# Embedding steps handed on chunk by chunk, and a last norm whose root is applied to the rows

**Profile.** The page is one execution under the profiler, slowest core; times in us unless marked ns, Lnnn a source line. Parts: engine busy times, 40 slices in busy tenths (PEclk is TensorE's granted clock), DMA queues, the critical chain, the costliest instruction groups (busy, mean ns, idle before and its releaser), DMA issues.

```text
span 1539.0 us, 23297 instructions
## 1 busy us (share of the span) xinstructions
PE 1405.3 (91%) x9593; PEld 1123.2 (73%) x9593; DVE 916.2 (60%) x1482; ACT 670.7 (44%) x995; POOL 126.1 (8%) x142
## 2 busy tenths in 40 slices
PE   5798689799999999999997899998899998999995
PEld 2775449444444478888997788888788887888884
DVE  3524323532223278876878788765788767788653
ACT  2432342111111255554477455554455555555542
POOL 1001121011111110001000100010100014000001
PEclk7888768799999999999998999999899999999997
DMA  7440365699999655555623455454355454455520
GB/s 291 161 164 28 140 282 212 265 407 413 407 397 386 273 219 192 192 179 204 267 83 110 151 199 198 165 198 166 123 193 194 164 216 148 164 196 200 186 100 28
DMA packets 48749, 317.79 MB, mean 206 GB/s; under 512 B 9923, under 2 KB 9924, under 8 KB 11396
## 3 DMA queue, kind: packets, MB, share of 16 engines
q1 hardware_dynamic: 42464, 307.12, 52.6%
q0 software_dynamic: 4704, 4.58, 1.0%
q10 hardware_dynamic: 1476, 4.61, 0.8%
HBM read 359.26 MB, written 1.05 MB: 234 GB/s over the span
## 4 chain that ended last, share of the span: by engine, by line
PE 78%; DVE 8%; ACT 6%; DMA 5%; issue 2%; POOL 1%; ACTq 0%; POOLq 0%; DVEq 0%; SPq 0%
PE psum L511 32%; PE psum L512 16%; PE psum L911 7%; DMA arena<-in_experts_gate_up,index_i 3%; PE psum L484 3%; PE psum L485 3%; PE psum L486 3%; DVE w_lo L1655 2%; PE psum L943 2%; PE psum L702 2%; PE psum L893 2%; DMA raw<-in_stream 1%; PE psum L581 1%; ACT w_hi L1186 1%; PE psum L956 1%
## 5 line engine op out<-in xcount | busy, mean ns | idle before, releaser
L511 PE MATMUL psum<-a_both,w_hi 128*128 128x512 f32 x1408 | 503.8, 402 | 9.8 <-DVE a_both L1702 9.8
L1655 DVE TENSOR_TENSOR w_lo<-raw,w_hi 128x2048 fp32r<-128x2048 f32 x168 | 381.9, 2286 | 128.4 <-ACT w_hi L1186 128.4
L512 PE MATMUL psum<-a_both,w_lo 128*128 128x256 f32 x1408 | 397.6, 282 | 0.0
L1186 ACT ACTIVATE w_hi<-raw 128x2048 fp32r<-128x2048 f32 x168 | 317.0, 1901 | 37.3 <-PE psum L486 34.0
L511 PEld LDWEIGHTS psum<-a_both,w_hi 128*128 128x128 f32 x1408 | 267.0, 190 | 76.7 <-issue 11.3
L512 PEld LDWEIGHTS psum<-a_both,w_lo 128*128 128x128 f32 x1408 | 268.8, 191 | 0.1
L511 PE MATMUL psum<-h_all,w_hi 128*128 128x512 f32 x704 | 244.6, 392 | 0.0
L512 PE MATMUL psum<-h_all,w_lo 128*128 128x256 f32 x704 | 197.1, 280 | 0.0
L484 PE MATMUL psum<-a_both,w_hi 128*128 128x256 f32 (+1 forms) x560 | 164.2, 293 | 26.8 <-DVE a_both L1702 10.0
L485 PE MATMUL psum<-a_both,w_hi 128*128 128x256 f32 (+1 forms) x560 | 162.0, 289 | 0.0
L486 PE MATMUL psum<-a_both,w_lo 128*128 128x256 f32 (+1 forms) x560 | 161.7, 289 | 0.0
(11 more groups left out here) (347 smaller groups left out, 1688.1 us busy)
## 6 DMA issues: line engine op xcount, KB each, us to landing
raw<-in_stream SPq DMA_DIRECT2D x191, 1024.0 KB, 4.8
expert_w<-in_experts_gate_up SPq DMA_DIRECT2D x64, 1024.0 KB, 10.7
expert_w<-in_experts_down SPq DMA_DIRECT2D x32, 1024.0 KB, 12.7
arena<-in_bands ACTq DMA_DIRECT2D x1, 3840.0 KB, 13.7
expert_w<-in_taps SPq DMA_DIRECT2D x1, 2048.0 KB, 8.2
arena<-in_x SPq DMA_DIRECT2D x1, 1024.0 KB, 6.2
out<-arena SPq DMA_DIRECT2D x2, 512.0 KB, 2.6
raw<-in_stream SPq DMA_DIRECT2D x1, 768.0 KB, 6.0
```

The source lines that it names most:

```text
L511: T_.matmul(bank[b][:, :], wh, x, start=first, stop=False, skip_group_check=True)
L512: return T_.matmul(bank[b][:, 0:T], wl, x[:, 0:T], start=False, stop=last, skip_group_check=True)
L1186: S.activation(w_hi[n % N_SPLIT][:, 0:size], raw[i % N_RAW][:, 0:size], ACT.Copy).then_inc(hi_made.sem, hi_made.up(i))
L1655: V.tensor_tensor(w_lo[n][:, 0:size], raw[i % N_RAW][:, 0:size], w_hi[n][:, 0:size].bitcast(F32), ALU.subtract).then_inc(lo_made.sem, lo_m ...
```

**Starting point.**

| | before |
|---|---|
| median of 3 runs (lowest to highest), us | 1547.29 (1544.18 to 1550.97) |
| the profiled execution: time, span, us | 1540.61, 1539.0 |
| TensorE busy, share of the span | 1405.3 us, 91% |
| VectorE busy | 916.2 us, 60% |
| ScalarE busy | 670.7 us, 44% |
| chain that ended last, TensorE's share | 78% |

**Computes.**

```python
h = h + 0.5 * swiglu(rms_norm_2(h, ffn2_norm[i]), ...)
gate = jax.nn.sigmoid(rms_norm_2(h, ple_norm[i]) @ ple_w_gate[i])   # 1024 x 1024
h = h + gate * (p[i] @ ple_w_proj[i])                                # 256 x 1024
# behind layer 0: the feed-forward of layer 1, which begins with rms_norm_2(h, ffn1_norm[1])
# behind layer 1:
return rms_norm_2(h, final_norm)       # x * rsqrt(mean(x*x) + eps) * g;  256 tokens x 1024
```

**Patch.** In both embeddings ScalarE loads the table and takes the root ahead of its weight splits, VectorE makes `rstd` ahead of its own, and TensorE spreads the root halfway through gate load 2. `start(0)` to `start(2)` run first, with weight splits between them; then each `end(j)` is followed at once by the work on its two chunks (`chunk`). `start(3)` stands ahead of `end(1)`, and the split of the load for unit 2 of the next feed-forward behind all chunks. At the end VectorE applies only the gain, TensorE transposes and sums the squares by chunk (without GpSimd), and the root, per token, scales the rows as ScalarE (tokens 0 to 127) and VectorE (128 to 255) evacuate them; four half-row stores take the place of two.

```diff
 # tensor_program
-                column_product((name, "gate", 2), 2)
-                spread_root(st, "x", 3)
+                column_product((name, "gate", 2), 2, halfway=lambda: spread_root(st, "x", 3))
                 T_.wait_ge(st.dve.sem, st.dve.at(("x", "rstd")))
                 column_product((name, "gate", 3), 3)
...
             st = tail
-            T_.wait_ge(st.pool.sem, st.pool.at(("x", KD - 1)))
-            sums_of_squares(st, "x", 0)
-            spread_root(st, "x", 0)
-            T_.wait_ge(st.dve.sem, st.dve.at(("y", KD - 1)))
-            for t in range(TT):
-                for half in range(2):
...
-                        last = T_.transpose(bank[b][:, k * P:(k + 1) * P],
-                                            normed[:, 4 * half + k, t * P:(t + 1) * P], ident)
+            for k in range(KD):
+                T_.wait_ge(st.dve.sem, st.dve.at(("y", k)))
+                half = k // 4
+                for t in range(TT):
+                    last = T_.transpose(bank[2 * half + t][:, k % 4 * P:(k % 4 + 1) * P],
+                                        normed[:, k, t * P:(t + 1) * P], ident)
...
+                T_.wait_ge(st.act.sem, st.act.at(("x", "sq", k)))
+                for t in range(TT):
+                    last = T_.matmul(bank[4][:, t:t + 1],
+                                     dense_squares[:, k, t * P:(t + 1) * P], ones[:, 0:1],
...
 # scalar_program
-            def embedding(layer):
+            def embedding(layer, chunk):
                 st, name = ple[layer], f"ple_{layer}"
                 ahead((name, "gate", 0))
+                prepare(ACT.Sqrt)
+                root(st, "x")
                 ahead((name, "gate", 2))
-                root(st, "x")
                 for j in range(4):
                     if j == 3:
-                        ahead((name, "gate", 3))
+                        chunk(0)
+                        chunk(1)
...
+                for k in range(2, KD):
+                    chunk(k)
+                ahead((name, "gate", 3))
...
+            def after_embedding(k):
+                st = ffn["ffn1_1"]
+                S.wait_ge(st.dve.sem, st.dve.at(("h", k)))
...
+                hi(st, "h_hi", k, normed[:, k, :])
+                for n in {1: (0, 1)}.get(k, (k,) if k else ()):
+                    square(st, xT, n)
...
+            def last_chunk_of_x(k):
+                S.wait_ge(tail.dve.sem, tail.dve.at(("y", k)))
                 square(tail, xT, k)
...
+            embedding(1, last_chunk_of_x)
+            prepare(ACT.Sqrt)
             root(tail, "x")
+            S.wait_ge(tail.dve.sem, tail.dve.at(("x", "roots")))
+            for half in range(2):
+                S.wait_ge(tail.pe.sem, tail.pe.at(("y", half)))
+                S.activation(y_tok[:, 0, half * 512:(half + 1) * 512], bank[2 * half][:, :],
+                             ACT.Copy, scale=roots2[:, 0:1]).then_inc(
...
 # vector_program, embedding
                 sum_squares_start(st, "x", KD, 3)
-                ahead((name, "gate", 2))
                 sum_squares_end(st, "x", 3)
...
-                for j in range(4):
-                    if j == 3:
-                        ahead((name, "gate", 3))
-                    start(j)
-                    if j:
-                        end(j - 1)
-                end(3)
+                start(0)
+                start(1)
+                splits(E[name, "gate", 2] + AHEAD - 1)
+                start(2)
+                ahead((name, "gate", 2))
+                end(0)
+                chunk(0)
+                start(3)
+                chunk(1)
+                for j in range(1, 4):
+                    end(j)
+                    chunk(2 * j)
+                    chunk(2 * j + 1)
+                ahead((name, "gate", 3))
...
+            def after_embedding(k):
+                V.wait_ge(ple[0].dve.sem, ple[0].dve.at(("xT", k // 2)))
+                scaled_split(ffn["ffn1_1"], k, gain_of("ffn1_norm_2", 1))
...
+            def last_chunk_of_x(k):
+                V.wait_ge(ple[1].dve.sem, ple[1].dve.at(("xT", k // 2)))
+                V.tensor_scalar(normed[:, k, :], xT[:, k, :], col("final_norm_2", k), None,
+                                ALU.mult).then_inc(tail.dve.sem, tail.dve.up(("y", k)))
+
+            embedding(1, last_chunk_of_x)
+            d = tail.dve
+            V.wait_ge(tail.pe.sem, tail.pe.at(("x", "sum")))
+            token_roots(tail, "x", bank[4][:, 0:TT], D, roots2)
...
+                V.tensor_scalar(y_tok[:, 1, half * 512:(half + 1) * 512], bank[2 * half + 1][:, :],
+                                roots2[:, 1:2], None, ALU.mult).then_inc(
+                    d.sem, d.up(("y", 1, half)))
 # gpsimd_program
-            add_squares(tail)
```

More of the change, by code:

```diff
@@ L473, in sync_program @@
                             ).then_inc(raw_in[i % N_RAW].sem, raw_in[i % N_RAW].up(i, 16))
-            for t in range(TT):
[L475 to L478, removed]
+            for t, half in ((0, 0), (1, 0), (0, 1), (1, 1)):
+                who = tail.act if t == 0 else tail.dve
+                L.wait_ge(who.sem, who.at(("y", t, half)))
+                L.dma_start(out[t * P:(t + 1) * P, half * 512:(half + 1) * 512],
+                            y_tok[:, t, half * 512:(half + 1) * 512]).then_inc(
+                    out_done.sem, out_done.up((t, half), 16))
+            L.wait_ge(out_done.sem, 16 * 2 * TT)
         def tensor_program(T_):
@@ L490, in await_split, with column_product @@
                 T_.wait_ge(lo_made.sem, lo_made.at(i))
-            def column_product(key, b, width=CW, chunks=KD, wait_x=None):
+            def column_product(key, b, width=CW, chunks=KD, wait_x=None, halfway=None):
                 i = E[key]
@@ L504, in column_product @@
                                         (a_hi[:, k, :], a_lo[:, k, :]), k == 0, k == chunks - 1)
+                    if halfway and m0 == 0:
+                        halfway()
                     m0 += m
@@ L1159, in tensor_program @@
             st = tail
-            T_.wait_ge(st.pool.sem, st.pool.at(("x", KD - 1)))
-            sums_of_squares(st, "x", 0)
-            spread_root(st, "x", 0)
-            T_.wait_ge(st.dve.sem, st.dve.at(("y", KD - 1)))
-            for t in range(TT):
-                for half in range(2):
-                    b = 1 + 2 * t + half
-                    for k in range(4):
-                        last = T_.transpose(bank[b][:, k * P:(k + 1) * P],
-                                            normed[:, 4 * half + k, t * P:(t + 1) * P], ident)
-                    last.then_inc(st.pe.sem, st.pe.up(("y", t, half)))
+            for k in range(KD):
[4 more added lines that the diff above has]
+                                        normed[:, k, t * P:(t + 1) * P], ident)
+                if k % 4 == 3:
+                    last.then_inc(st.pe.sem, st.pe.up(("y", half)))
+                T_.wait_ge(st.act.sem, st.act.at(("x", "sq", k)))
+                for t in range(TT):
+                    last = T_.matmul(bank[4][:, t:t + 1],
+                                     dense_squares[:, k, t * P:(t + 1) * P], ones[:, 0:1],
+                                     start=k == 0 and t == 0, stop=k == KD - 1,
+                                     skip_group_check=True)
+            last.then_inc(st.pe.sem, st.pe.up(("x", "sum")))
         def scalar_program(S):
@@ L1604, in scalar_program @@
                          lambda: turn_p(ffn["ffn2_0"]))
[L1605 to L1608, removed]
+            def after_embedding(k):
+                st = ffn["ffn1_1"]
+                S.wait_ge(st.dve.sem, st.dve.at(("h", k)))
+                if k == 0:
+                    S.wait_ge(w_used.sem, w_used.at(E["ple_0", "gate", 3]))
+                hi(st, "h_hi", k, normed[:, k, :])
+                for n in {1: (0, 1)}.get(k, (k,) if k else ()):
+                    square(st, xT, n)
+            embedding(0, after_embedding)
             feed_forward("ffn1_1", lambda m: scaled_split(pool_mix, m, last_unit("ffn1_1")))
@@ L1629, in scalar_program @@
                          lambda: turn_p(ffn["ffn2_1"]))
-            embedding(1)
-            for k in range(KD):
-                S.wait_ge(ple[1].dve.sem, ple[1].dve.at(("xT", k // 2)))
+            def last_chunk_of_x(k):
+                S.wait_ge(tail.dve.sem, tail.dve.at(("y", k)))
                 square(tail, xT, k)
+            embedding(1, last_chunk_of_x)
+            prepare(ACT.Sqrt)
             root(tail, "x")
[L1636 to L1641, removed]
+            S.wait_ge(tail.dve.sem, tail.dve.at(("x", "roots")))
[3 more added lines that the diff above has]
+                             ACT.Copy, scale=roots2[:, 0:1]).then_inc(
+                    tail.act.sem, tail.act.up(("y", 0, half)))
         def vector_program(V):
@@ L2428, in vector_program @@
                          lambda: turn_p(ffn["ffn2_1"]))
[L2429 to L2437, removed]
+            def last_chunk_of_x(k):
```

(7 more changed lines are left out.)

**Estimate beforehand.** TensorE's products set most of the launch, but a chain through VectorE and ScalarE sets the two changed stretches. Gains of 9 us at the end and 10 behind layer 0 make 19: 1547.3 - 19 is 1528, stated as 1529, range 1522 to 1537.

**After the run.** Run time went down by 1.4%.

| | before | after |
|---|---|---|
| median, us (lowest to highest) | 1545.9 (1544.18 to 1550.97) | 1522.89 (1519.36 to 1524.05) |
| ratio, 95% interval | | 0.9863 (0.9833 to 0.9892) |
| the profiled execution: time, span, us | 1540.61, 1539.0 | 1522.23, 1520.9 |
| TensorE busy | 1405.3 us, 91% | 1397.2 us, 92% |
| VectorE busy | 916.2 us, 60% | 914.2 us, 60% |

The quotient of the two medians is 0.9851, inside the interval.

The account below looks back on a forecast made before the run.

Parts of the forecast that it names:

- Behind layer 0: Stretch from layer 0's embedding into the next feed-forward: root first and chunks handed on as added gain 10 to 11 us, say 10.
- The order of the steps: Behind layer 0: root first, chunks handed on as added, VectorE pacing the units, then unit 2's split holding TensorE.
- The first chunk: Behind layer 0, by VectorE's durations: first chunk ready near 1081, the last near 1090.5.
- the root's copy: Behind layer 0: the root goes ahead of the two weight splits of 4.40 us, about 5 us sooner.
- the first two units: Next feed-forward behind layer 0: paced by VectorE, they end near 1092.5, where they ended at 1105.29 before.
- the split then held TensorE: Behind layer 0: unit 2's weight split, now behind the chunks, holds TensorE to about 1094.5.
- The end: From the last gate product to the span's end: the end comes near 1530, about 9 us earlier than 1539.0.
- The gate's last product: At the end of the launch: 0.5 us taken off because gate 3 starts sooner.
- The gate's last steps and gains: At the end: start(3), three end calls of two 0.70 us operations and seven gains, 7.8 us before the 0.5 deduction.
- The root: At the end, behind the gate's steps and gains: the root with its table takes about 3 us.
- The store: Last step of the launch, behind an evacuation of two halves: takes the 2.7 us that it took before.
- The slower way: Behind layer 0: TensorE, starved between chunks, runs units 0 to 3 at about half speed, losing 20 to 25 us; about 1552.

**Why the prediction was right.**

**The main cause.** The change took 18.8 us out of two short stretches in which TensorE stood waiting for VectorE and ScalarE, and nothing out of the rest. Behind layer 0, from VectorE's first operation on the root to TensorE's first product of unit 2 of the next feed-forward, it took 10.9 us (37.98 to 27.06); from the same operation in layer 1's embedding to the end it took 7.9 us (36.23 to 28.33). The 397.3 us between are the same to 0.1 us. With layer 0's part alone the kernel's ratio was 0.991, with the end's part alone 0.9951, with both 0.9863.

**Which part does it.** Behind layer 0 neither part of the change does it alone. With only the root moved ahead of the weight splits that stretch fell by 3.8 us: TensorE had its gate load 3 done early and then waited 9.10 us for the next feed-forward's input, since VectorE still had gate load 3's weight split (3.5 us with the wait for it) and the last three `end` calls ahead of the first chunk. With only the hand-on (chunks passed on as they are added, and that split behind them) it fell by 3.8 us too: gate load 3 waited 4.0 us for the root and then ran partly at the lower clock (0.73 in the mean), and VectorE idled 3.84 us for it before it could go on. Together they take 10.9 us, 7.1 more than either. It is in the waits that neither suffices: the root alone saved 1.0 us of TensorE's waits and the hand-on alone 2.8, both together 7.5; the products, by subtraction, got 2.8 and 1.0 us shorter, and 3.4 together. Whether the hand-on or the moved split does more was not tried. At the end the parts add: the root ahead is worth 0.8 us (28.33 with it, 29.12 without), the hand-on with the new norm about 7.1.

**Behind layer 0, forecast 10 us, measured 10.9.** The order of the steps held. The first chunk was forecast ready near 1081, the last near 1090.5, and unit 2 held by its split to about 1094.5; measured, with this execution's later start of 0.66 us taken off, they were at 1080.8, 1090.8 and 1094.6. Three sizes inside were off and did not move that end: the root's copy was forecast about 5 us sooner and came 7.4 us sooner (10.8 us behind the first root operation before, 3.4 after); the first two units were forecast done near 1092.5 and were at 1093.6, with the same 0.66 us taken off; and the split then held TensorE by 0.5 us, not by 2. Not named as a gain in the forecast was the clock: of the 10.9 us, 7.5 are waits (10.1 to 2.6), and the remaining 3.4 are products that ran at a granted clock of 0.58 to 0.76 before and of 1.00 after. The sum held that all the same, since it set the old end of the two units (1105.29) against a new one paced by VectorE.

**The end, forecast 9 us, measured 7.9.** Here single terms were mis-sized. The gate's last product came 0.8 us sooner, where 0.5 was forecast. The gate's last steps and gains were put at 7.8 us and took 6.9 (1504.6 to 1511.5), since the gains, put at 0.41 us each as the old norms, came about 0.27 us apart. The root was put at 3 us behind them and took 4.2. What the forecast left out is that TensorE still had the transposes and sums of the last chunks to do, until 1514.3, at 1.17 us a chunk; its granted clock had fallen to 0.50 at about 1509.7, and ahead of that a chunk took 0.91 us. The load of the root's table, done at 1513.3, was hidden behind that work. An estimate from these rows: at the full clock TensorE would have been done first, and the root, bound by its table, would have come about 1 us sooner; no run shows it. The store was put at the 2.7 us of the old one and took 3.75. The likely reason, which no run isolates: all of the 1 MB comes free only behind the root, in four stores issued one after another over 1.82 us, where the old kernel sent off its first half 1.7 us ahead of the second. Whether two whole-row stores would be quicker was not tried.

**The slower way.** The forecast's way to end slower was that TensorE, starved between chunks, would run the next units at half speed. It did not: its longest gaps, ahead of the first chunk and of the second, were 1.48 and 0.66 us, and the granted clock stayed at 1.00 there. The Trainium skill's page "TensorE: Matmul & The Clock Gate" (section "HAM oscillation — how this bites in real kernels") says that long waits for data between groups of products can send the clock back to its lower level again and again. The traces agree for the waits of 4.0 and 5.4 us before the change, behind which the clock fell, and for the gaps of 1.48 and 0.66 us after it, behind which it did not. The fall at the end of the changed kernel is not explained by a long wait: no gap there was over 0.66 us.

**The total.** 19 us were forecast from the trace before, and the stretches gave 18.8. That the two are so close is in part luck: the forecast was 0.9 us too low behind layer 0 and 1.1 too high at the end. As a time, 1529 us was forecast with a range of 1522 to 1537, and 1522.89 was measured, inside the range but only 0.9 us from its lower end. The medians differ by 23.0, the ratio stands for 21 and its interval for 17 to 26 us; what is over 18.8 is not placed in any stretch. Ahead of the changed stretches the profiled executions differed by up to 13 us (VectorE's first root operation behind layer 0 came between 1060.41 and 1073.69) for kernels that are the same up to there, so spans of single executions can't be compared to a few us. The stretches between marks can: where two kernels share a stretch's code they agreed to 0.03 us.

**What to carry to other kernels.**

Where two waits stand in a row for the same engine's chain, taking one away may only lengthen the next: with the root moved alone, waits of 4.0 and 5.4 us became one of 9.1. Follow the chain of the engine that releases both (here VectorE), and hand its results on in the order in which the next stage eats them. Compare single traces by stretches between instructions that both have, not by spans.

**What the runs showed of the hardware.**

TensorE's clock: in the kernel before, behind waits of 4.0 and 5.4 us, it was granted at its lower level of 1.2 GHz (0.50 of full speed from 1090 to 1092), and products of 512 columns took 0.43 us each in the chain of waits instead of 0.23; in the changed kernel's same stretch, behind waits of 0.5 to 1.5 us, it stayed at 2.4 GHz. In layer 0's stretch that was 3.4 of 10.9 us, about half as much as the waits themselves.

```profile
1090.00:1092.00 2.00, 0.23 (x1) 0.26 (x2) 1.78 (x6) 1.25 (x5) 0.39 (x1) 0.50 0.67 283
```

A short gap is no guarantee. At the end of the changed kernel TensorE ran gate load 3 without a gap until 1504.4, then transposes and sums of chunks with gaps of 0.48, 0.66 and 0.30 us, and from about 1509.7 the clock was at 1.2 GHz. It fell in the same place in both other traces with this end, of the kernel with layer 0's part left out and of the one with the root in its old place: the last chunks ran at 0.50 there too.

VectorE's scaling of a chunk (128 x 256) took 0.34 us alone and, behind layer 0, 0.71 (after) to 0.82 us (before) while GpSimd summed squares beside it. The Trainium skill's page "SBUF — State Buffer" (section "SBUF: two separate sides") says that GpSimd and certain VectorE operations take a shared pair of ports by a lock held for the whole instruction, and that the other one blocks. The traces fit that, with those durations; they show the longer operation, not the lock. Two rows of before, VectorE's and GpSimd's:

```profile
1092.68 0.82 DVE L2135 TENSOR_SCALAR normed<-xT,vec 128x256 f32<-128x256 f32 x1
```

```profile
1091.61 7.14 POOL L2449 TENSOR_TENSOR dense_squares<-dense_squares 128x256 f32<-128x256 f32 x7 [40.77 <-ACT dense_squares L1203]
```

In the changed kernel the last norm no longer uses GpSimd, and each of its chunk scalings took 0.34 to 0.35 us.
